# Expert slabs of a mixture-of-experts stage read as one 16 KB piece per partition

**Trace summary.** How to read it: one execution, slowest core, us unless ns; L and a number is a source line. 1 busy time by engine, 2 the same in 40 slices (tenths; PEclk the granted TensorE clock), 3 DMA queues, 4 the chain that set the end, 5 groups by cost and what they waited for, 6 DMA issues and landing times.

```text
span 3063.2 us, 34578 instructions
## 1 busy us (share of the span) xinstructions
PE 2571.3 (84%) x15483; PEld 1843.4 (60%) x15483; DVE 573.0 (19%) x1327; ACT 428.6 (14%) x881; POOL 151.3 (5%) x274
## 2 busy tenths in 40 slices
PE   6978878656665565556999999999999999999999
PEld 4666574211211221112888777888888886788888
DVE  2455533000000000001100533110010024231000
ACT  3333322000000000000100135110010012430100
POOL 0253240000000000000000000000000000000000
PEclk9988988877777878778999999999999999999999
DMA  7434328999999999999534333344344343434330
GB/s 237 145 84 125 109 64 355 416 416 415 418 418 417 416 418 418 416 417 407 196 115 162 130 112 143 138 139 150 138 165 144 118 165 111 150 110 165 138 129 36
DMA packets 253313, 686.47 MB, mean 224 GB/s; under 512 B 36684, under 2 KB 73965, under 8 KB 220397
## 3 DMA queue, kind: packets, MB, share of 16 engines
q1 hardware_dynamic: 248813, 683.74, 59.2%
q10 hardware_dynamic: 4352, 0.53, 0.1%
HBM read 680.04 MB, written 4.19 MB: 223 GB/s over the span
## 4 chain that ended last, share of the span: by engine, by line
PE 64%; DMA 28%; DVE 2%; SPq 2%; ACT 1%; POOL 1%; issue 1%; ACTq 0%; DVEq 0%
PE bank L1648 22%; PE bank L1673 10%; DMA slab_ring<-in_moe_w_gate 9%; PE bank L1774 8%; DMA slab_ring_more<-in_moe_w_gate 7%; DMA slab_ring<-in_moe_w_down 6%; DMA slab_ring_more<-in_moe_w_down 5%; PE bank L372 3%; PE bank L1633 3%; PE bank L1697 3%; PE bank L1298 2%; PE bank L1717 2%; PE bank L1837 1%; SPq L1212 1%; PE bank L1734 1%
## 5 line engine op out<-in xcount | busy, mean ns | idle before, releaser
L1648 PE MATMUL bank<-layer_uT,slab_ring 128*128 128x256 f32 x2560 | 553.2, 379 | 0.0
L1648 PEld LDWEIGHTS bank<-layer_uT,slab_ring 128*128 128x128 f32 x2560 | 486.4, 190 | 66.1
L1298 PE MATMUL bank<-slab_ring,chosen_xT 128*32 128x512 f32 x1248 | 203.4, 787 | 138.3 <-DMA slab_ring<-in_moe_w_up 77.3
L1673 PE MATMUL bank<-ffn_hidden,slab_ring 128*128 128x256 f32 x1408 | 304.5, 379 | 0.0
L1673 PEld LDWEIGHTS bank<-ffn_hidden,slab_ring 128*128 128x128 f32 x1408 | 267.5, 190 | 36.4
L1774 PE MATMUL bank<-layer_uT,slab_ring 128*128 128x256 f32 x1024 | 235.4, 384 | 0.0
L1298 PEld LDWEIGHTS bank<-slab_ring,chosen_xT 128*32 128x32 f32 x1248 | 39.0, 127 | 290.5 <-DMA slab_ring<-in_moe_w_up 120.3
L1298 PE MATMUL bank<-slab_ring_more,chosen_xT 128*32 128x512 f32 x800 | 132.5, 796 | 93.1 <-DMA slab_ring_more<-in_moe_w_up 48.0
L1774 PEld LDWEIGHTS bank<-layer_uT,slab_ring 128*128 128x128 f32 x1024 | 191.1, 191 | 31.7 <-issue 7.7
L372 PE MATMUL bank<-uT,slab_ring 128*128 128x512 f32 (+1 forms) x384 | 146.5, 536 | 1.2 <-DVE uT L848 1.2
L1298 PE MATMUL bank<-slab_ring,beaten_then_hidden 128*32 128x256 f32 x1216 | 97.3, 481 | 56.4 <-DMA slab_ring<-in_moe_w_down 50.2
(11 more groups left out here) (373 smaller groups left out, 2538.7 us busy)
## 6 DMA issues: line engine op xcount, KB each, us to landing
slab_ring<-in_w_up SPq DMA_DIRECT2D x44, 2048.0 KB, 8.0
slab_ring<-in_moe_w_up SPq DMA_DIRECT2D x39, 2048.0 KB, 28.3
slab_ring<-in_moe_w_gate SPq DMA_DIRECT2D x39, 2048.0 KB, 26.5
slab_ring<-in_moe_w_down SPq DMA_DIRECT2D x38, 2048.0 KB, 28.4
slab_ring<-in_w_in SPq DMA_DIRECT2D x28, 2048.0 KB, 7.9
slab_ring_more<-in_moe_w_down SPq DMA_DIRECT2D x26, 2048.0 KB, 30.8
slab_ring_more<-in_moe_w_gate SPq DMA_DIRECT2D x25, 2048.0 KB, 27.3
slab_ring_more<-in_moe_w_up SPq DMA_DIRECT2D x25, 2048.0 KB, 28.2
```

The lines of the kernel that those rows point to most:

```text
L1298: ins = nc.tensor.matmul(out[32 * c:32 * c + 32, 0:cols], x, slot_of((q * EXPERT_SLABS + i) % NRE).rearrange("p (k n) -> p k n", k=2 if co ...
L1648: i = nc.tensor.matmul(bank[:, (j % 2) * T:(j % 2 + 1) * T], w[:, k * 512 + j * P:k * 512 + (j + 1) * P], x[:, k, :], start=(j % 2 == 0 an ...
L1673: i = nc.tensor.matmul(ps[4 + m // 2][:, (m % 2) * T:(m % 2 + 1) * T], w[:, (k - k0) * D + m * P:(k - k0) * D + (m + 1) * P], hid[:, k, :] ...
```

**Starting point.**

| what | value |
|---|---|
| time, median of 3 runs | 3067.54 us (3066.99 to 3073.14) |
| the profiled execution's own time | 3065.0 us |
| its span | 3063.2 us |
| mean granted TensorE clock | 0.918 |
| PE busy, share of the span | 2571.3 us, 84% |
| PE weight loads busy | 1843.4 us, 60% |
| DVE, ACT, POOL busy | 19%, 14%, 5% |
| bytes moved, mean rate | 686.47 MB, 224 GB/s |
| chain that ended last | PE 64%, DMA 28% |

**Reference program.**

```python
def ec_moe(u, w_router, w_gate, w_up, w_down):
    B, T, D = u.shape
    cap = (EC_CAPACITY_FACTOR * T) // N_EXPERTS
    aff = jax.nn.softmax((u @ w_router).astype(jnp.float32), axis=-1)
    gates, idx = lax.top_k(jnp.swapaxes(aff, 1, 2), cap)
    bidx = jnp.arange(B)[:, None, None]
    xs = u[bidx, idx]
    hid = jax.nn.silu(jnp.einsum('becd,edf->becf', xs, w_gate)) * jnp.einsum('becd,edf->becf', xs, w_up)
    ys = jnp.einsum('becf,efd->becd', hid, w_down) * gates[..., None].astype(u.dtype)
    return jnp.zeros_like(u).at[bidx, idx].add(ys)

# in first_block, with shift sh_f and scale sc_f from the modulation
h = h + gt_f * ec_moe(modulate(rmsnorm(h, norm_ffn_g[i]), sh_f, sc_f),
                      moe_w_router[i], moe_w_gate[i], moe_w_up[i], moe_w_down[i])
```

**Patch.** Within a slab, partition p now takes adjacent rows: rows 2p and 2p+1 of the 256 rows of a gate or up slab, rows 4p to 4p+3 of the 512 rows of a down slab. Either way this is one piece of 16 KB per partition, and the slab as a whole covers the same 2 MB as before. The contraction index is thereby dealt to the partitions in another order, so the stationary operands follow: the gather of the chosen tokens takes every second column of a block of 256, and the transpose of the hidden values every fourth of 512. The gain and shift columns are needed in the same order. They are permuted once, in the router, by 16 matmuls with halves of the identity as the stationary operand into bank 7, and ScalarE copies them into a new tile, `chosen_gain_shift`, ahead of its square root.

```diff
--- before.py
+++ after.py
@@ -1107,8 +1107,7 @@
 
     kind, j = GATE_UP_DOWN[i]
     w = env.inputs[{"g": "moe_w_gate", "u": "moe_w_up", "d": "moe_w_down"}[kind]][0]
-    w = w[bass.ds(e, 1)].rearrange("o (k p) n -> p (o k) n", p=P)
-    return w[:, j * 4:j * 4 + 4, :] if kind == "d" else w[:, j * 2:j * 2 + 2, :]
+    return w[bass.ds(e, 1)].rearrange("o (j p r) n -> p (o j) r n", p=P, r=4 if kind == "d" else 2)[:, j]
 
 
 def moe_prefetch(nc, env, sp, first, end):
@@ -1129,6 +1128,7 @@
     G = 4
     GC = D // G
     utok = sb("u_token_major", [P, NT, D])
+    gain = sb("chosen_gain_shift", [P, 2, 4, 2])
     more = sb("slab_ring_more", [P, NRE - NR, SLAB])
     LAG = 4
     beats = sb("beaten_then_hidden", [P, LAG * (T + P)])
@@ -1246,6 +1246,13 @@
             i = nc.tensor.transpose(ps[0][:, T + t * P:T + (t + 1) * P], lgT[:, t * P:(t + 1) * P], ident)
         i.then_inc(pre.next("lg_ps"), 1)
 
+        for r in range(2):
+            for s, src in enumerate((env.mcoef[:], modT[:, 0, 24:32])):
+                for h in range(2):
+                    i = nc.tensor.matmul(ps[7][64 * h:64 * h + 64, 8 * s + 4 * r:8 * s + 4 * r + 4], const[:, C_ID, r:P:2], src[:, h:KC:2], start=(r == 0 and s == 0), stop=True, skip_group_check=True)
+        i.then_inc(pre.next("lg_ps"), 1)
+
+        pe.wait_ge(pre.sem["lgT"], 2)
         pe.wait_ge(pre.sem["m_aff"], 1)
         def rank_rows(e):
 
@@ -1277,7 +1284,7 @@
         def chosen(out, k, onehot):
 
             for t in range(NT):
-                i = nc.tensor.matmul(out, utok[:, t, k * P:(k + 1) * P], onehot[:, t], start=(t == 0), stop=(t == NT - 1), skip_group_check=True)
+                i = nc.tensor.matmul(out, utok[:, t, k // 2 * T + k % 2:(k // 2 + 1) * T:2], onehot[:, t], start=(t == 0), stop=(t == NT - 1), skip_group_check=True)
             return i
 
         pe.wait_ge(pre.sem["picked"], 2)
@@ -1327,7 +1334,7 @@
                             pe.wait_ge(ex.sem["xg"], q // 4 * 2 + q % 4)
                         pe.wait_ge(ex.sem["hidden"], q + 1)
                         for c in range(4):
-                            ins = nc.tensor.transpose(ps[2][:, c * P:(c + 1) * P], hid[:, c * P:(c + 1) * P], ident)
+                            ins = nc.tensor.transpose(ps[2][:, c * P:(c + 1) * P], hid[:, c:512:4], ident)
                         ins.then_inc(ex.next("hidT_ps"), 1)
                         pe.wait_ge(ex.sem["hidT"], q + 1)
                     for kk in range(4):
@@ -1354,6 +1361,9 @@
                 if half or t:
                     act.wait_ge(pre.sem["m_sq"], 2 * half + t)
                 nc.scalar.activation(junk, ps[1 + 2 * half + t][:, :], ACT.Square, accum_out=ssq[:, half, t:t + 1]).then_inc(pre.next("m_sq"), 1)
+        act.wait_ge(pre.sem["lg_ps"], 2)
+        i = nc.scalar.activation(gain[:].rearrange("p s j r -> p s r j"), ps[7][:, 0:16].rearrange("p (s r j) -> p s r j", s=2, r=2), ACT.Copy)
+        i.then_inc(pre.next("lgT"), 1)
         act.wait_ge(pre.sem["m_self"], 1)
         nc.scalar.activation(rn[:, 1, :], rn[:, 0, :], ACT.Sqrt, scale=1.0 / D, bias=env.eps[:, 0:1]).then_inc(pre.next("m_root"), 1)
         act.wait_ge(pre.sem["m_max"], 1)
@@ -1366,7 +1376,7 @@
         for n in (1, 3):
             act.wait_ge(pre.sem["xs_ps"], n + 1)
             for k in (2 * n, 2 * n + 1):
-                i = nc.scalar.activation(xg[:, 0, k, :], first_bank(k), ACT.Identity, scale=env.mcoef[:, k:k + 1], bias=modT[:, 0, 24 + k:25 + k])
+                i = nc.scalar.activation(xg[:, 0, k, :], first_bank(k), ACT.Identity, scale=gain[:, 0, k // 2, k % 2:k % 2 + 1], bias=gain[:, 1, k // 2, k % 2:k % 2 + 1])
             i.then_inc(pre.next("xs_out_a"), 1)
         for q in range(EXPERTS):
             act.wait_ge(env.slab_free, freed(q, slabs_through("g", 3) - EARLY_MOD))
@@ -1422,7 +1432,7 @@
         for n in (0, 2):
             dve.wait_ge(pre.sem["xs_ps"], n + 1)
             for k in (2 * n, 2 * n + 1):
-                i = nc.vector.tensor_scalar(xg[:, 0, k, :], first_bank(k), env.mcoef[:, k:k + 1], modT[:, 0, 24 + k:25 + k], ALU.mult, ALU.add)
+                i = nc.vector.tensor_scalar(xg[:, 0, k, :], first_bank(k), gain[:, 0, k // 2, k % 2:k % 2 + 1], gain[:, 1, k // 2, k % 2:k % 2 + 1], ALU.mult, ALU.add)
             i.then_inc(pre.next("xs_out"), 1)
         dve.wait_ge(pre.sem["picked"], 2)
 
@@ -1442,7 +1452,7 @@
             elif q % 4 in (1, 2) and q + 4 < EXPERTS:
                 dve.wait_ge(ex.sem["xg_ps"], q // 4 * 2 + q % 4)
                 for k in range(4 * (q % 4 - 1), 4 * (q % 4)):
-                    i = nc.vector.tensor_scalar(xg[:, (q // 4 + 1) % 2, k, :], ps[2][:, (k % 4) * P:(k % 4 + 1) * P], env.mcoef[:, k:k + 1], modT[:, 0, 24 + k:25 + k], ALU.mult, ALU.add)
+                    i = nc.vector.tensor_scalar(xg[:, (q // 4 + 1) % 2, k, :], ps[2][:, (k % 4) * P:(k % 4 + 1) * P], gain[:, 0, k // 2, k % 2:k % 2 + 1], gain[:, 1, k // 2, k % 2:k % 2 + 1], ALU.mult, ALU.add)
                 i.then_inc(ex.next("xg"), 1)
             if q == EXPERTS - 1:
                 dve.wait_ge(ex.sem["lvecs_ps"], 1)
```

**After the run.** The edit saved 0.62% of the run time.

The changed kernel took 3051.65 us (median of 5 runs, 3046.56 to 3054.09) against 3067.54 for the kernel before: a ratio of 0.9938, 95% interval 0.9921 to 0.9955. By the medians that is 15.9 us faster (their quotient is 0.9948); the ratio compares all five runs of each kernel and agrees with their means, 3050.85 and 3069.92, which are 19.1 us apart. The prediction was 3050. The profiled execution took 3049.56 us with a span of 3047.8.

A forecast was written before the change was run, and what follows sets the result against it. The prediction took the expert stage to be bound by its loads. From 3067.5 us it took 20 for fewer packets and added 3 for the router, giving 3050 us, range 3038 to 3066.

The forecast's parts named there:

- a time saved per byte shortens the stage almost one for one: Expert stage: all sixteen DMA engines busy (share 1.01 to 1.03), PE about 60%, so faster loads shorten it almost equally.
- The saving of 20 us: Expert loads, 526 to 1425 us: 37819 fewer packets, times 8.5 ns, over 16 engines, is 20 us.
- 8.5 ns per packet: Expert slab loads: each packet costs a DMA engine about 8.5 ns beside its bytes, from 4 KB and 8 KB pieces.
- 37819 packets fewer: Expert loads, 526 to 1425 us: 16 KB pieces halve 30756 packets of 8 KB and quarter 29921 of 4 KB.
- 427 GB/s for 16 KB: Expert slab loads: 16 KB pieces move at about 427 GB/s, against 411 at 4 KB and 421 at 8 KB.
- The cost of 3 us in the router: Router: sixteen small matmuls and one copy delay the square root; with the ring nearly dry this reaches the end, +3 us.
- delayed ScalarE's square root by 2.5 us: Router: PE free from 485.8, 0.2 us estimated per small matmul, so the root comes about 2.5 us later than 486.97.
- 16 KB would be no better than 8 KB (3062 us): Expert loads: only the down slabs gain, time about 3062 us; no chance of its own given.
- stream like 4 KB pieces (3086 us): Expert loads: 374.9 MB at 410 GB/s take 914 us instead of 899, time about 3086 us; chance of slower 0.12.

**Why the prediction was right, and which of its terms was not.**

The main cause: in the expert stage the kernel waits for its weights, and the DMA engines move them faster when a piece is longer, because each packet costs an engine about 9 ns beside its bytes. With pieces of 16 KB instead of 8 and 4 KB, the rate in the stage rose from 417 to 427 GB/s, and the kernel took 3051.65 us instead of 3067.54 (medians; over all runs the ratio is 0.9938, 0.9921 to 0.9955).

**What bounds the stage.** The prediction said that a time saved per byte shortens the stage almost one for one, since the DMA share was 1 with PE about 60% busy. So it was: from the first expert matmul to the first dense one, 931.8 us became 913.3.

**The saving of 20 us.** The prediction took 8.5 ns per packet from two stretches (411 GB/s with 4 KB pieces, 421 with 8 KB), counted 37819 packets fewer, and forecast 427 GB/s for 16 KB. The count and the rate held. The price came out near 9 ns. The prediction had put 410 GB/s for the 411 of its own stretch; with 411 it is 7.6 ns and 18 us, though other stretches of down slabs do show 410 (1116 to 1133 and 1177 to 1193 us). Over the 820 us from 580 to 1400, with the time per MB as 820 us over the bytes moved:

| kernel | packets per MB | us per MB | ns per packet and engine, against the change |
|---|---|---|---|
| before | 170.2 | 2.3977 | 9.1 |
| gate and up slabs alone | 128.6 | 2.3732 | 8.9 |
| down slabs alone | 109.9 | 2.3638 | 9.3 |
| the change, four tenths of the slabs landing in 4 KB pieces | 141.0 | 2.3746 | 7.7 |
| the change | 69.3 | 2.3402 | |
| the change, six slabs ahead | 69.4 | 2.3398 | |

The last column is the difference in us per MB to the change, over the difference in packets, times 16 engines. Before the change and with either half, it is nearly constant. Cutting the pieces while keeping rows and order gives back most of the cost, so the number of packets carries most of the gain. It gives 7.7 ns rather than 9.1: up to a sixth of the effect may be due to something else, such as the order of the reads, and this stays open (the cut pieces also land 32 bytes apart, which was not tried by itself). How far the queue runs ahead plays no part, for with as few slabs in flight as before the change (landing 26 us after issue) the changed kernel still loaded at 427 GB/s. At 9.1 ns the 37819 packets are worth 21.5 us; less the 3.3 us of dry loads told below, that estimate leaves 18.2, and the stage became 18.5 us shorter. With the down slabs alone changed it became 13.8 us shorter, with the gate and up slabs alone 7.4, and in both the loads did not fall dry; together that is 21.2.

**The cost of 3 us in the router was wrong in its cause.** The prediction gave each of the sixteen small matmuls 0.2 us and so delayed ScalarE's square root by 2.5 us. That step failed: all sixteen took 0.66 us and ran beside ScalarE's last square, and the root started 0.98 us after the start of that square, against 0.99 before. Something else cost about as much. In the traced execution the loads fell dry when the first slab was used, at 191 GB/s for 6 us, which is 6 x (1 - 191/428) = 3.3 us of lost loading. All slots were filled, and the next load could only be issued once TensorE had used up the first slab.

Two things brought this about. Counted from the issue of the first of the nine slabs loaded ahead (467.78 us before, 471.60 after), the nine were through after 45.7 us instead of 47.7, since the loads are faster; that belongs to the change. And the next load was issued after 47.6 us instead of 46.0, since TensorE took 3.55 us for the first slab instead of 1.91. There the granted clock was 0.67 and then 0.50, the lower of its two levels (1.2 GHz), where it had been 1.00 (2.4 GHz). With the gate and up slabs alone changed, the clock was 1.00 there, the first slab took 1.92 us, and the loads did not fall dry. So the lower clock is not seen whenever the gather is strided; what lowered it stays open.

The first expert matmul came 3.7 us later than in the trace before, but that did not dry the loads up, as they too were issued 3.8 us later. Of these 3.7 us, 2.5 had arisen before the router, in code that the change does not touch (first expert matmuls came between 511.9 and 521.3 us in the six traces). The router won back 0.5. Another 1.7 us lie in the gather of the chosen tokens, 5.58 us instead of 3.85; but the granted clock there was 0.70 instead of 1.00, and with the same strided gather at 1.00 two other kernels took 4.05. So the strided columns themselves cost 0.2 us, and the sum came within 2 us of the measured median partly because one cost stood in for another.

**The rivals.** That 16 KB would be no better than 8 KB (3062 us) or stream like 4 KB pieces (3086 us) is excluded: with the gate and up slabs alone changed, their slices (20.5 us each) rose from about 421 to between 424 and 430 GB/s, and the kernel took 0.9973 of the time before (0.9959 to 0.9987).

**What is left.** Continued to no packets at all, the line of the table gives 2.3402 - 69.3 x 9.1 / 16000 = 2.301 us per MB, or about 435 GB/s, an estimate from these rows. The page "DMA: Bandwidth & Descriptors" of the Trainium skill, in the section "Where 436 GB/s comes from", puts the ceiling of the 16 ports into the on-chip memory at 435 GB/s. The trace agrees with that as a limit: it shows 427, with under 2% left.

**What to carry to other kernels.**

Where loads bound a stage, get two rates from the trace for two lengths of adjacent piece, take the cost of a packet from them, and count the packets that a new layout removes; here that gave the gain of a 2.4% faster load within 2 us (20 forecast, 18.5 measured from the first expert matmul to the first dense one). A contraction index can be dealt to the partitions in any order, so each partition can take adjacent rows, as long as the stationary operand follows. Price added instructions by where they fall: small matmuls beside another engine's work were free, but a faster load fills its ring sooner and then can wait for the first use, here for 3.3 us in the traced execution.

**What the runs showed of the hardware.**

SyncE's issue of a load was long before the change and short after it. Below is one of the six groups of its own instructions (ns min/median/max), from 600 to 1300 us, before and after; the medians of all six run from 2.6 to 7.7 us before and from 0.33 to 0.95 after.

```profile
L1207 SPq DMA_DIRECT2D slab_ring_more<-in_moe_w_down x18: 4622/7688/10692, 676.7 to 1292.5; - x18
```

```profile
L1207 SPq DMA_DIRECT2D slab_ring_more<-in_moe_w_down x19: 327/898/2875, 659.9 to 1299.2; - x19
```

Packets per us times the mean time from issue to landing estimates the packets in flight: about 71 x 29 = 2060 before, 54 x 36 = 1940 with the gate and up slabs alone changed, 59 x 32 = 1910 with the cut pieces, but 30 x 46 = 1360 after the change, where the ten slots end it. That looks as if an issue were held up once about 2000 packets wait. But with the down slabs alone changed it is 47 x 35 = 1650, and there too issues took 2.4 to 5.6 us (medians of the six groups). So no one number of waiting packets comes out of these runs, and what holds an issue up stays open; with as few slabs in flight as before the change every issue took 0.33 us, and the rate was still 427 GB/s.
